# A hybrid encoder layer on eight cores: means by accumulating matmuls, normalisation on the vector engine, a longer attention ring, and h1 transposed by a DMA from SBUF to SBUF

## The diff under test

1. **Block U.** `adds` is gone. PE's `mean` runs eight accumulating matmuls with the ones directly over the eight tiles of squares, each half as soon as ACT has written it. `bchunk` moves between the two u evictions of its step, `cchunk` stays behind the z evictions. The scaling of wk moves to the head of step 15. The normalisation of the first x tile moves from POOL to the end of DVE's program.

```diff
-            e.wait_ge(s_halo, 16)
-            P.d_x[0].wait(e, 3)
-            for h in range(2):
-                xs = xb[0][:, 4 * h:4 * h + 4, :]
-                q.tensor_tensor(out=xs, in0=xs, in1=P.rsn[:, 0, :].unsqueeze(1).broadcast_to([128, 4, 512]),
-                                op=ALU.mult).then_inc(P.s_hn, 1)
...
-                e.wait_ge(s_ssum, s - 1)
+                B.wait_full(e, ("ms", s - 2))
...
-                e.wait_ge(s_ssum, s + 1)
                 B.wait_empty(e, k)
-                B.filled(k, q.matmul(B.f32(k), lhsT=ones[:], rhs=ssum[s % 2][:], start=True, stop=True))
+                for kt in range(8):
+                    if kt % 4 == 0:
+                        e.wait_ge(s_sq, 2 * s + 1 + kt // 4)
+                    ins = q.matmul(B.f32(k), lhsT=ones[:], rhs=sq[s % 2][:, kt, :], start=(kt == 0), stop=(kt == 7))
+                B.filled(k, ins)
...
-            def adds(s):
-                e.wait_ge(s_sq, 2 * s + 2)
-                x = sq[s % 2]
-                TT(x[:, 0:4, :], x[:, 0:4, :], x[:, 4:8, :], ALU.add)
-                TT(x[:, 0:2, :], x[:, 0:2, :], x[:, 2:4, :], ALU.add)
-                if s >= 2:
-                    B.wait_full(e, ("ms", s - 2))
-                q.tensor_tensor(out=ssum[s % 2][:], in0=x[:, 0, :], in1=x[:, 1, :], op=ALU.add).then_inc(s_ssum, 1)
...
-            adds(0)
...
+                if s == 15:
+                    P.d_wk.wait(e, 0)
...
-                if s + 1 < 16:
-                    adds(s + 1)
+                if s in d_chunk:
+                    bchunk(d_chunk[s])
...
-                    bchunk(d_chunk[s])
...
-                if s == 15:
-                    P.d_wk.wait(e, 0)
...
+            e.wait_ge(s_halo, 16)
+            P.d_x[0].wait(e, 3)
+            for h in range(2):
+                xs = xb[0][:, 4 * h:4 * h + 4, :]
+                q.tensor_tensor(out=xs, in0=xs, in1=P.rsn[:, 0, :].unsqueeze(1).broadcast_to([128, 4, 512]),
+                                op=ALU.mult).then_inc(P.s_hn, 1)
```

```diff
-                if k % 2 == 0 and k <= 14:
-                    normed(e, q, k // 2)
-        def normed(e, q, i):
...
-                q.tensor_tensor(out=xs, in0=xs, in1=P.rsn[:, i + 1, :].unsqueeze(1).broadcast_to([128, 4, 512]),
...
+            def normed(i):
...
+                    q.tensor_tensor(out=xs, in0=xs, in1=P.rsn[:, i + 1, :].unsqueeze(1).broadcast_to([128, 4, 512]),
...
+                    if i == 3 and k % 2 == 0 and k <= 14:
+                        normed(k // 2)
```

```diff
+NE = 6
+LAG = 4
...
+        E = [sbt(nc, st, "E%d" % i, [128, 1024], BF16) for i in range(NE)]
+        nz = [sbt(nc, st, "nz%d" % i, [128, 512], F32) for i in range(2)]
...
-            odd = [x for x in range(36) if x % 9 in (1, 3, 5, 7)]
+            odd = [x for x in range(36) if x % 4 == 2]
...
+                e.wait_ge(s_nz, m + 1)
...
-                q.tensor_tensor(out=r, in0=r, in1=z, op=ALU.mult).then_inc(s_rz, 1)
...
+                q.tensor_tensor(
+                    out=X.mixn[:, hp, :].rearrange("p (j c r) -> p j c r", j=8, c=8)[:, :, :, r0:r0 + nr],
+                    in0=nz[m % 2][:, 0:64 * nr].rearrange("p (c r j) -> p j c r", c=8, r=nr),
+                    in1=rd[m % 2][:, 0:64 * nr].rearrange("p (c r j) -> p j c r", c=8, r=nr), op=ALU.mult).then_inc(s_mix, 1)
...
+            for n in range(NI + LAG + 4):
+                if n >= LAG + 4 and n % 4 == 0:
+                    logs((n - LAG - 4) // 4)
...
-                if n == 16:
+                if n == 64:
...
+                if n >= NE:
+                    e.wait_ge(s_pv, n - NE + 1)
+                B.emptied(k, q.activation(out=E[n % NE][:, 0:2 * m].rearrange("p (h m) -> p h m", h=2),
...
+                if n % 4 == 0 and m >= 2:
+                    by_dve, nth = shared(m - 2)
+                    e.wait_ge(s_nz, m - 1)
+                    e.wait_ge(s_rec if by_dve else s_ln, nth if by_dve else 2 * nth - 1)
...
-                    weighted(n - 2)
+                if n >= LAG:
+                    weighted(n - LAG)
...
-                e.wait_ge(s_rz, m + 1)
...
+                e.wait_ge(s_pv, 4 * m + 4)
+                e.wait_ge(s_mix, m - 1)
...
+                    o, v = nz[m % 2][:], ps[:, 0:512]
+                q.tensor_tensor(out=o, in0=v, in1=z, op=ALU.mult).then_inc(s_nz, 1)
...
-                if n >= 6 and n % 4 == 2:
-                    reciprocals((n - 6) // 4)
-                if n >= 7 and n % 4 == 3:
-                    gated((n - 7) // 4)
+                if n >= LAG + 4 and n % 4 == 0:
+                    gated((n - LAG - 4) // 4)
+                    reciprocals((n - LAG - 4) // 4)
```

```diff
+NH = 5
+NO = 6
...
+        h1 = [sbt(nc, st, "h1_%d" % i, [128, D], F32) for i in range(NH)]
+        et = [sbt(nc, st, "et%d" % i, [128, D], F32) for i in range(NO)]
...
+        d_trn = [c.loads("trn%d" % i) for i in range(2)]
...
-            if t >= 1:
-                B.take(("gate", t - 1), 4)
+            if t >= 2:
+                B.take(("gate", t - 2), 4)
...
+                if 1 <= t < 33:
+                    u = t - 1
+                    e.wait_ge(s["h1b"], u + 1)
+                    if u >= 2:
+                        B.wait_full(e, ("gate", u - 2))
+                    d_trn[u % 2].start(q.dma_start_transpose(out=h1T[u % 2][:], in_=h1b[u % 2][:]))
...
+                if t >= 4:
+                    e.wait_ge(s["fin"], t - 3)
+                    d_out[(t - 4) % NO].start(q.dma_start(out=dr["out"][t - 4], in_=et[(t - 4) % NO][:]))
...
-            q.tensor_copy(out=ident[:], in_=h1[0][:, 0:128]).then_inc(s["set"], 1)
...
+                if t >= 3:
+                    u = t - 3
...
+                    q.tensor_tensor(out=et[u % NO][:], in0=et[u % NO][:], in1=h1[u % NH][:], op=ALU.add).then_inc(s["fin"], 1)
...
-                        B.wait_full(e, ("trn", t - 2))
...
+                        d_trn[t % 2].wait(e, t // 2 - 1)
+                    q.activation(out=h1b[t % 2][:], in_=h1[t % NH][:], func=AF.Copy).then_inc(s["h1b"], 1)
...
-                if t >= 1:
-                    k = ("trn", t - 1)
-                    e.wait_ge(s["set"], 1)
-                    e.wait_ge(s["h1b"], t)
-                    B.wait_empty(e, k)
-                    for kt in range(8):
-                        ins = q.transpose(out=B.b16(k)[:, 128 * kt:128 * kt + 128],
-                                          in_=h1b[(t - 1) % 2][:, 128 * kt:128 * kt + 128], identity=ident[:])
...
+                if t >= 2:
+                    k = ("gate", t - 2)
...
-                    B.wait_read(e, ("trn", t - 1))
+                    d_trn[t % 2].wait(e, t // 2 - 1)
...
-                            ins = q.matmul(B.pair(k)[:, 512 * h:512 * h + 512], lhsT=h1T[(t - 1) % 2][:, kt, :],
+                            ins = q.matmul(B.pair(k)[:, 512 * h:512 * h + 512], lhsT=h1T[t % 2][:, kt, :],
...
-                if 1 <= t < 33:
-                    k = ("trn", t - 1)
-                    B.wait_full(e, k)
-                    if t >= 3:
-                        B.wait_full(e, ("gate", t - 3))
-                    B.emptied(k, q.tensor_copy(out=h1T[(t - 1) % 2][:].rearrange("p a b -> p (a b)"), in_=B.b16(k)))
...
+                    if t >= NH:
+                        e.wait_ge(s["fin"], t - NH + 1)
+                    q.scalar_tensor_tensor(out=h1[t % NH][:], in0=B.pair(k), scalar=rr[:, 0, t:t + 1], in1=X.npost[:],
...
+                    if t >= NO:
+                        d_out[t % NO].wait(e, t // NO - 1)
+                    q.scalar_tensor_tensor(out=et[t % NO][:], in0=B.pair(k), scalar=rr[:, 1, t:t + 1], in1=X.plen[:],
```

120 lines of the change are left out of this document (39 added, 81 removed).

## The computation

```
hn = rms_norm(h, norm_pre)
proj = hn @ w_in
u_s, z_s, q, k, v, z_n = jnp.split(proj, splits, axis=-1)
y_s = s5_bidirectional(u_s, ...)
y_s = jax.nn.gelu(y_s)
y_s = y_s * jax.nn.sigmoid(y_s @ w_glu + b_glu)
y_s = y_s * jax.nn.silu(z_s)
y_n = neighborhood_attention_2d(q, k, v, na_rpb) * jax.nn.silu(z_n)
mix = jnp.concatenate([y_s, y_n], axis=-1) @ w_out
h = h + rms_norm(mix, norm_post)
e = rms_norm(p @ w_ple, ple_norm)
h = h + jax.nn.sigmoid(h @ w_ple_gate) * e
```

## Where the time went without the edit

| what | value |
|---|---|
| median of 3 runs (lowest, highest) | 1415.93 us (1415.26, 1415.97) |
| the profiled execution's own time | 1414.26 us |
| its span (slowest core, core 5) | 1412.7 us |
| spans of the eight cores | 1398.0 to 1412.7 us |
| PE busy | 1036.9 us, 73% |
| DVE busy | 1004.7 us, 71% |
| ACT busy | 630.2 us, 45% |
| POOL busy | 284.2 us, 20% |
| mean granted clock of PE, core 5 | 0.866 |

### Its profile

The page is one execution under the profiler, slowest core; times in us unless marked ns, Lnnn a source line. Parts: engine busy times, 40 slices in busy tenths (PEclk is TensorE's granted clock), DMA queues, the critical chain, the costliest instruction groups (busy, mean ns, idle before and its releaser), DMA issues. The chain is left out here.

```text
span 1412.7 us, 21528 instructions; the slowest of 8 cores (1398.0 to 1412.7 us)
## 1 busy us (share of the span) xinstructions
PE 1036.9 (73%) x6624; PEld 512.1 (36%) x6624; DVE 1004.7 (71%) x1405; ACT 630.2 (45%) x975; POOL 284.2 (20%) x279
## 2 busy tenths in 40 slices
PE   2666768735679797797878544666754999999986
PEld 0222323313345353453545322333331444444442
DVE  1678889687576777777775225777773788888884
ACT  1453334202344343443534265656553656566542
POOL 2000000052020211202100001122120344554443
PEclk9788888978799998998999856777675999999998
DMA  9947877983233433343324464654205344443331
GB/s 182 179 75 149 167 148 142 202 147 79 67 105 118 120 88 87 104 143 94 96 83 133 142 201 113 178 154 128 72 27 137 108 134 141 140 132 122 117 108 60
DMA packets 87135, 173.91 MB, mean 123 GB/s; under 512 B 17776, under 2 KB 58864, under 8 KB 82672
## 3 DMA queue, kind: packets, MB, share of 16 engines
q1 hardware_dynamic: 80256, 128.10, 28.9%
q0 software_dynamic: 6768, 44.44, 19.5%
HBM read 153.76 MB, written 61.08 MB: 152 GB/s over the span
## 5 line engine op out<-in xcount | busy, mean ns | idle before, releaser
L1353 PE MATMUL ps<-sb_E,sb_Vb 128*64 128x256 bf16 (+4 forms) x1088 | 99.9, 311 | 74.8 <-DVE sb_E L1382 70.0
L1382 DVE TENSOR_TENSOR sb_E<-sb_E,sb_x 128x1024 bf16<-128x1024 bf16 (+3 forms) x128 | 83.7, 671 | 83.9 <-ACT sb_E L1306 83.4
L1306 ACT ACTIVATE sb_E<-ps 128x1024 bf16<-128x1024 f32 (+5 forms) x144 | 113.6, 811 | 57.2 <-PE ps L1329 56.3
L1629 PE MATMUL ps<-sb_wgate,sb_h1T 128*128 128x512 bf16 x512 | 118.1, 384 | 13.2 <-DVE sb_h1T L1650 11.4
L884 PE MATMUL ps<-sb_x,sb_wk 128*128 128x512 bf16 x288 | 86.9, 456 | 50.8 <-DVE sb_zg L1005 38.5
L406 PE MATMUL ps<-sb_x,sb_wu 128*128 128x512 bf16 x480 | 121.8, 418 | 0.0
L1353 PEld LDWEIGHTS ps<-sb_E,sb_Vb 128*64 128x64 bf16 x1088 | 59.7, 135 | 112.2 <-issue 109.3
L1071 DVE TENSOR_TENSOR_SCAN sb_R<-sb_rho,sb_wr 128x256 f32<-128x256 f32 x64 | 94.3, 1474 | 6.6
L1524 POOL TENSOR_TENSOR sb_et<-sb_et,sb_h 128x1024 f32<-128x1024 f32 x32 | 91.1, 2848 | 11.8 <-DVE sb_et L1639 11.8
L1329 PE MATMUL ps<-sb_Qb,sb_Kb 64*128 64x256 bf16 (+3 forms) x544 | 60.1, 305 | 44.2 <-DMA sb_Kb<-k_d 24.8
L1273 POOL TENSOR_TENSOR sb_rd<-sb_rd,sb_Zb 128x512 f32<-128x512 f32 (+1 forms) x36 | 41.9, 1165 | 222.7 <-DVE sb_rd L1391 146.7
(11 more groups left out here) (206 smaller groups left out, 2205.2 us busy)
## 6 DMA issues: line engine op xcount, KB each, us to landing
sb_xo<-xo SPq DMA_DIRECT2D x32, 512.0 KB, 4.1
out<-sb_et SPq DMA_DIRECT2D x32, 512.0 KB, 3.3
sb_x<-xs POOLq DMA_DIRECT2D x15, 1024.0 KB, 11.8
sb_x<-xn POOLq DMA_DIRECT2D x9, 1024.0 KB, 9.0
u_d<-sb_ust SPq DMA_DIRECT2D x128, 64.0 KB, 2.8
sb_Ub<-u_d SPq DMA_DIRECT2D x32, 256.0 KB, 4.8
v_d<-sb_Vs SPq DMA_DIRECT2D x9, 768.0 KB, 6.7
sb_Vb<-v_d SPq DMA_DIRECT2D x9, 768.0 KB, 11.3
```

The lines of the kernel that those rows point to most:

```text
L1306: B.emptied(k, q.activation(out=E[n % 4][:, 0:2 * m].rearrange("p (h m) -> p h m", h=2), in_=B.pair(k).rearrange("p (h m) -> p h m", h=2)[ ...
L1353: ins = q.matmul(ps[rows, o0:o0 + c7], lhsT=lhsT, rhs=E[n % 4][:, x0:x0 + c7], start=(n % 4 == 0 and kb == 0), stop=(n % 4 == 3 and kb == ...
L1382: q.tensor_tensor(out=ev, in0=ev, in1=tv, op=ALU.mult).then_inc(s_prob, 1)
L1629: ins = q.matmul(B.pair(k)[:, 512 * h:512 * h + 512], lhsT=h1T[(t - 1) % 2][:, kt, :], rhs=X.wgate[:, kt, 512 * h:512 * h + 512], start=(k ...
```

## Measured

The edit saved 7.8% of the run time.

The changed kernel took 1301.8, 1303.2 and 1313.0 us, against a median of 1415.95 us of four runs of the kernel before: a ratio of 0.922, with a 95% interval of 0.917 to 0.928. The forecast was 1258 with a range of 1238 to 1312. So two of the three times lie just inside the upper end of the range and one 1 us above it, and the gain is a good 110 us instead of 158.

A forecast was written before the change was run, and what follows sets the result against it. No engine was taken as full over the whole span; each block had its own waits. Terms -24 - 1 - 57 - 53 - 22 = -157 us from 1414.26 gave 1257, 1258 by the median; range 1238 to 1312.

The forecast's parts named there:

- gate products over 9.4 us apart: Block T: the sign that would prove the prediction wrong; it expected gate products 8.65 us apart.
- Rival C: Blocks U, A, M: nearer hidden bounds cost +10 to +16, +29, +24; two together give 1285 to 1300 us; chance 0.17.
- rival B: Block T: the transposing transfer sets the turn, 10.5 us giving 1317 or 12.0 us giving 1365; chance 0.17.
- Block U, -25: Block U: -21.6 us from six pairs at 27.4 us, -2.4 from four earlier steps, -1 at the end.
- They do not shrink: Block U: transfers stay busy 27.0 us per pair, so the pair is put at 27.4 us; -36 if only PE holds it.
- the stall itself goes: Block U: PE's 7.30 us wait for the summed squares vanishes, since squares come from ACT with no DVE between.
- Block M, -57: Block M: scans freed of POOL's normalisation give -8.3 and -57 us, a later twist costs +8; -33 if it moves fully.
- Block A, -53: Block A: -10 us for the wait near item 16, -43 from 28 full groups at 5.25 instead of 6.8 us.
- Six buffers and a lag of four smooth: Block A: buffers and lag even out groups with and without a DVE reciprocal, taken at 5.25 us per full group.
- Block T, -22: Block T: -17 us from PE's shorter turn, -6 from DVE's dropped copy, +1 for the last tile, if the transfer is hidden.
- D: Block T: slower kernel, the transposition holding the queue so a turn takes 15.2 us, 1468 us in all; chance 0.06.
- PE's turn is 40 matmuls, 8.65 us: Block T: without transposes and the short wait for DVE the turn falls from 9.38 us, -0.73 for 23 turns, -17.

The follow-up runs named there:

- m_odd: Changed kernel with the first half of each block M normalisation one slot earlier, behind the odd slot's angles: block M 456.9 us, ratio 0.904.
- a_ring: Changed kernel with block A's ring of four and lag of two from before, instead of six and four: block A 245.0 us, ratio 0.949.
- a_flat: Changed kernel with POOL's product in block A in one contiguous piece, without the reordering of mixn: block A 190.3 us, ratio 0.912.
- t_fin: Changed kernel in which POOL's final addition also waits for DVE's addition of xo: block T 312.1 us, 1272.7 us in all, ratio 0.8995.
- t_oldfin: Changed kernel with block T of before (transposes on PE), POOL's final addition waiting for DVE's addition of xo: block T 333.8 us, ratio 0.911.

## Looking back

### Why the prediction was right, and where it was not

- **Direction and range** were right, but the range was met with luck. The forecast of 1258 was 44 to 55 us too low, and by its own sign the prediction of block T was wrong: it named gate products over 9.4 us apart, and they stand 9.6 apart. PE's wait of at most 3 us in block U and slots of 24 to 25 us in block M did not come either. Rival C's cases give 1285 to 1300, rival B's nearer one 1317; the time lies between, mostly for reasons that neither names.
- **Block U, -25**: -21 at the median, and only -10 for the core that ended last (301.8 to 291.8). Two steps failed, in opposite directions. "They do not shrink", of the 27.0 us of busy transfers, is wrong: a pair with as many bytes takes PE's 24.2 us at a DMA share of 0.96, and that was the bound of -36 that I gave. And "the stall itself goes" took no account of DVE's evictions. PE waits for them 23 to 39 us a core, 6.7 to 15.0 us at the longest. Part of it is parameter work in one piece (8.41 us), part stores of which DVE waits for one in the middle of `bchunk`, which now stands between two evictions. I had given that edit no price.
- **Block M, -57**: -46. The scans gained what was said, and the delay of the twist was sized well: 1.25 us of wait more in an even slot, where I had 1.1. The failed step is that I priced that delay at its own length and put nothing for TensorE's clock. Behind the longer wait the clock falls and PE's matmuls take 1.7 to 1.9 us more; six or seven times that is about the missing 11 us. m_odd takes away the longer wait, and with it both parts: 17 us back.
- **Block A, -53**: -51. The sum was near (groups of 5.5 us for 5.25, and the stall at item 16 gone), its reasoning only half right. I divided DVE's work per group, and in the changed kernel DVE is indeed full. But a_ring shows that with that same work and the old ring the block takes 245 us: the lighter DVE gives the time only together with the slack between the engines. "Six buffers and a lag of four smooth" the reciprocals did not come out as said: every fourth group is 7.8 us, the others 4.6. POOL's product was taken at 1.31 us and takes 2.29, since it now writes mixn reordered (1.49 in one piece, in a_flat), and DVE's wide products beside it are dearer by 0.7 us each. With them the rows give some 5.8 us of DVE a group, near the upper end of my 4.6 to 5.9; the instructions overlap a little, and the group is 5.4 to 5.5. That the middle of the two ends lay so near is partly luck.
- **Block T, -22**: +1.5. The transposition is hidden, as forecast (3.1 us to landing in 12.5 us of slack), so rivals B and D fall, and with them the estimate of 10.5 us from the page "VectorE: DVE Perf Modes" of the Trainium skill, section "The three transpose paths". With the other page's rule, that transposing DMAs are as fast as regular ones ("Advanced Engine Details and Errata", section "X-Bar Transpose (TRN2)"), the trace agrees as far as landing times tell: 256 KB in 3.1 us beside 512 KB in 5.2. The step that failed is "PE's turn is 40 matmuls, 8.65 us", taken as the turn of the block. The turn of 9.36 us had hidden how close DVE's was, with its addition of xo only 0.34 us ahead of POOL's. Without the copy and the transposes POOL's root falls beside `gate_e`, DVE's addition comes behind POOL's, and the lock lies on it in nearly every turn: 1.0 us a turn, all that was gained. The prediction had reckoned that lock in block T for nothing but the last nine turns, as a matter of the copy. t_fin has the forecast's own turn, 8.6 to 9.0, and the forecast's 22 us stand between t_oldfin and t_fin.

The rule of the Trainium skill, page "SBUF — State Buffer", section "Who interferes with whom", says that a DVE instruction with two SBUF inputs contends with a GpSimd instruction that reads SBUF, that the shared ports are an exclusive lock, and that the order of issue decides who blocks. The operations above agree (DVE's 1.23 us against 2.62, 0.69 against 1.65 and 2.57, POOL's 2.35 against 3.11 where DVE came first, and an unchanged 1.28 for the one that reads PSUM).

### What to carry to other kernels

Where two engines lock each other, list for each locked instruction what stands beside it after the change, since an edit that only removes work can move it under a longer one; then place the other engine's long instruction under one that does not lock. Moved work is free only in pieces that fit the idle time ahead of the next hand-over, and only before its reader: the same 4.5 us a pair of slots cost 2.8 us, nothing, or 8 us. A wait of PE that grows by 1.25 us can cost 3 us, when the clock falls behind it. A new wait for a store in the middle of an eviction chain costs some microseconds on most cores and 15 us on the last one, which is the one that counts.

### What the runs showed of the hardware

- A transposing DMA of 128x1024 bf16 from SBUF to SBUF lands 3.1 us after its issue and holds SP's queue 1.24 us; with one of 128x768 issued just ahead of it they land in 3.1 (the smaller) and 3.3 us.
- POOL's product of 128x512 f32 took 2.29 us with its inputs and its bf16 result in reordered strides, 1.49 in one piece beside the same instructions on DVE.
- A root of 128x1 on POOL took 1.34 us beside a DVE operation of 1.22 us with two SBUF inputs, and 0.55 alone. The small instruction waits for what is left of the large one.
- A wait of PE of 2.59 us instead of 1.34 was followed, on core 0 in the slot shown, by some 4 us at a granted clock of 0.56 to 0.58 instead of 1.00, and the slot's matmuls took 1.7 us longer.
- The same code of block T took 335.5 us in one kernel and 347.0 in another; the two run alike for seven turns and part where a root of POOL starts behind DVE's addition instead of ahead of it. Why it does is not shown.
